# A hybrid decoder step with its tiles prepared in three waves in place of two

### What is the reference?

```python
def layer(x, ...):
    xn = rmsnorm(x, g_mix)
    z = xn @ w_in                                   # 1024 -> 2560
    xr, gate, q, k, v = jnp.split(z, ...)
    xc = causal_conv(concat([conv_prev, xr]), conv_w, conv_b)
    hs, h_last = rg_lru(xc, w_a, b_a, w_x, b_x, lru_lambda, h_prev)
    y_rnn = hs * gelu(gate)
    # windows (128,1), (512,4), (2048,16), mixed by softmax denominators
    y_attn = mix_patterns([pattern(q, k, v, w, d) for w, d in DILATED_PATTERNS])
    x = x + concat([rmsnorm(y_rnn), rmsnorm(y_attn)]) @ w_out
    return x + peer(rmsnorm(x, g_ffn), w_query, sub_keys, expert_u, expert_v)

def peer_block(xc, w_query, sub_keys, expert_u, expert_v):
    qh = (xc @ w_query).reshape(C, 8, 2, 128)
    scores = einsum('chpe,hpne->chpn', qh, sub_keys)
    s, ix = lax.top_k(scores, 16)
    ...                                             # 128 experts of 16384 for each token
    u = expert_u[eid]                               # 128 rows of 1024 for each token
    act = gelu(einsum('cd,ced->ce', xc, u))
    return einsum('ce,ced->cd', g * act, expert_v[eid])
```

### What was edited?

The early wave is tiles 0 and 1, a middle wave is tiles 2 to 4, and the late wave is tiles 5 to 7 with the sample. The middle wave's stages and its routing are interleaved with the first tokens, in a program block of their own; the rest of the tokens with the late wave follow in a second block. The middle wave loads the weights once more and goes through DRAM as the late one does. The numbers of token steps that each stage is spread over are set anew (`PROJECT_STEPS` and the others). Left out of the diff are the bodies of the two blocks, which call the stages in their order, and small edits that let a wave have only two or three tiles.

```diff
@@ -457,6 +457,7 @@
     xr, qz = (here.y, here.q) if here else (take("xr", [P, 2, T]), take("qz", [P, 2, T]))
     kT = here.k if here else take("kT_z", [P, CC, T])
     xc, gr, gi, th = (take(x, [P, T]) for x in ("xc", "gr", "gi", "th"))
+    squares = qz.rearrange("p a n -> p (a n)")[:, 0:D] if here or 2 * T >= D else take("squares", [P, D])
     k_tok = take("k_tok", [P, 2, DR])
     v_tok = here.v if here else take("v_tok", [P, 2, DR])
     xr_of = lambda t: xr[:, t if here else t % 2, :]
...
@@ -944,7 +948,7 @@
         k_of, q_of = (lambda p: kT[:, p % 2, :]), (lambda p: qT[:, p % 2, :])
         v_of = lambda p, b, h: v[:, p % 2, b, HD * h:HD * h + HD]
     logits, prob = take("logits", [P, 2, KL]), take("prob", [P, 6, KL])
-    probT = take("probT", [P, 4 * NCH, HALF])
+    probT = take("probT", [P, 4 * NCH, min(KL, HALF)])
     stat = take("stat_a", [P, 4, 8])
     held = lambda d, h: prob[:, 2 * (d % 3) + h, 0:length(d)]
     slot = lambda d, h, x: probT[:, (2 * (d % 2) + h) * NCH + x, :]
...
@@ -2079,7 +2083,7 @@
             if g == 0 and part == 0:
                 pe.wait_ge(self.xt_landed, 16 * (r + 1))
             if part == 0:
-                pe.wait_ge(self.wq_landed[g], 16 * (1 if r < WAVE else 2))
+                pe.wait_ge(self.wq_landed[g], 16 * WAVE_OF[r])
             if part == 0 and NG * r + g:
                 pe.wait_ge(self.q_kept, NG * r + g)
             last = self.nc.tensor.matmul(self.qp, self.xt[:, part, :], self.w[:, g * KC + part, :],
...
@@ -2096,7 +2100,7 @@
                 last = self.nc.tensor.transpose(self.tp[:, n, :], self.q_tok[:, n * P:(n + 1) * P], self.ident[:])
             last.then_inc(self.q_turned, 1)
         else:
-            pe.wait_ge(self.keys_landed, 16 * (1 if r < WAVE else 2))
+            pe.wait_ge(self.keys_landed, 16 * WAVE_OF[r])
             pe.wait_ge(self.qT_kept, NG * r + g + 1)
             for n in range(4):
                 last = self.nc.tensor.matmul(self.tp[:, n, :], self.qT[:, n, :], self.keyT[:, 4 * g + n, :], start=True, stop=True)
...
@@ -2314,25 +2318,28 @@
         self.wgate = dram("wgate_far", (P, 2 * CC, P))
 
 
-WAVE = 4
+WAVES = (0, 2, 5, PT + 1)
+WAVE_OF = [sum(t >= first for first in WAVES[:-1]) for t in range(PT + 1)]
 ARENA = 26400
 REGION = 25700
 LEAD = 12
-ROUTE_STEPS = 44
-PROJECT_STEPS = 108
-ATTEND_STEPS = 104
-SAMPLE_STEPS = 32
-MERGE_STEPS = 60
-ALONG_FROM = 24
+ROUTE_STEPS = 42
+PROJECT_STEPS = (44, 88)
+ATTEND_STEPS = (38, 88)
+SAMPLE_STEPS = 30
+MERGE_STEPS = (30, 44)
+ALONG_FROM = 22
 ALONG_STEPS = 40
 OPENING = 18
+ATTEND_AT = 22400
 
 
 def program(nc, a):
     c = Consts()
     far = Far(nc, c)
     still = lambda cost: Still()
-    early, late = list(range(WAVE)), list(range(WAVE, PT))
+    early, middle, late = (list(range(first, min(last, PT))) for first, last in zip(WAVES, WAVES[1:]))
+    NE = len(early)
     with ExitStack() as ctx:
         s = Shop(nc, ctx, "program")
         c.ident, c.ones = s.sb("ident", [P, P]), s.sb("ones", [P, P])
...
@@ -2351,7 +2358,7 @@
             left = s2.sem("early_left")
             kept, top = Arena(region), Arena(arena)
             weights = OutWeights(s2, a, kept.take)
-            yaT = kept.take("yaT", [P, CC, WAVE * P])
+            yaT = kept.take("yaT", [P, CC, NE * P])
             here = Resident(kept.take, early)
             masks = Masks(nc, c, far, s2, kept.take, top.take)
             first_things = Constants(nc, a, c, far, s2, kept.take, pair[1])
...
@@ -2362,9 +2369,9 @@
             projection = project(nc, a, c, far, held, Doorway(left, 0), "project_early", early, top.take, banks + pair, still,
                                  first_things, masks, weights, here)
             attention = attend(nc, a, c, far, held, Doorway(left, 1), "attend_early", early, yaT,
-                               Arena(arena, (NG * KC + 4) * HALF).take, banks + pair, still, here, masks, router.load_weights, weights)
+                               Arena(arena, ATTEND_AT).take, banks + pair, still, here, masks, router.load_weights, weights)
             merging = merge(nc, a, c, far, held, Doorway(left, 2), "merge_early", early, yaT,
-                            Arena(region, 2 * CC * D + D + 2 * CC * WAVE * P).take, banks, along, here, weights,
+                            Arena(region, 2 * CC * D + D + 2 * CC * NE * P).take, banks, along, here, weights,
                             lambda sp: router.load_tokens(sp, 0))
             block = held.enter_context(nc.Block(no_gpsimd_drain=True))
 
...
@@ -2400,9 +2407,12 @@
         tok = Tokens(nc, c, ctx, a, far, s.sem("kept"))
         router.tok = tok
         left = s.sem("left")
-        gates = [Doorway(left, k) for k in range(6)]
-        begins = list(accumulate((OPENING + ROUTE_STEPS * (WAVE - 1), PROJECT_STEPS, ATTEND_STEPS, SAMPLE_STEPS, MERGE_STEPS)))
-        assert begins[-1] + LEAD + ROUTE_STEPS * (ASKED + 1) // RSTEPS <= P * WAVE - U_SLOTS, begins
+        gates = [Doorway(left, k) for k in range(10)]
+        parts = (OPENING + ROUTE_STEPS * (NE - 1), PROJECT_STEPS[0], ATTEND_STEPS[0], MERGE_STEPS[0],
+                 LEAD + ROUTE_STEPS * len(middle), PROJECT_STEPS[1], ATTEND_STEPS[1], SAMPLE_STEPS, MERGE_STEPS[1])
+        begins = list(accumulate(parts))
+        asked = LEAD + ROUTE_STEPS * (ASKED + 1) // RSTEPS
+        assert begins[3] + asked <= P * middle[0] - U_SLOTS and begins[-1] + asked <= P * late[0] - U_SLOTS, begins
 
         def paced(k):
             return lambda cost: Pace(tok, begins[k], begins[k + 1], cost, LEAD)
...
@@ -2412,26 +2422,31 @@
                 return Pace(tok, 0, OPENING, [0] * ASKED + [1] * (RSTEPS - ASKED))
             return Pace(tok, OPENING + ROUTE_STEPS * (r - 1), OPENING + ROUTE_STEPS * r, [1] * RSTEPS)
 
+        def middle_pace(r):
+            first = begins[3] + LEAD + ROUTE_STEPS * (r - middle[0])
+            if r == middle[0]:
+                return Pace(tok, first - LEAD, first + ROUTE_STEPS, [1] * RSTEPS, LEAD)
+            return Pace(tok, first, first + ROUTE_STEPS, [1] * RSTEPS)
+
         def late_pace(r):
-            if r == WAVE:
+            if r == late[0]:
                 return Pace(tok, begins[-1], begins[-1] + LEAD + ROUTE_STEPS, [1] * RSTEPS, LEAD)
             return Pace(tok, P * (r - 1) + 16, P * (r - 1) + 16 + RSTEPS, [1] * RSTEPS)
 
         with ExitStack() as held:
-            projection = project(nc, a, c, far, held, gates[1], "project_late", late + [PT], Arena(arena).take, pair, paced(0))
+            Shop(nc, held, "middle")
             taken = Arena(arena)
-            yaT = taken.take("yaT", [P, CC, (PT - WAVE) * P + NS])
+            yaT = taken.take("yaT", [P, CC, len(middle) * P])
             room = taken.used
-            attention = attend(nc, a, c, far, held, gates[2], "attend_late", late, yaT, taken.take, pair, paced(1))
+            projection = project(nc, a, c, far, held, gates[1], "project_middle", middle, Arena(arena).take, pair, paced(0))
+            attention = attend(nc, a, c, far, held, gates[2], "attend_middle", middle, yaT, taken.take, pair, paced(1))
             taken.used = room
-            samples = attend_sample(nc, a, c, far, held, gates[3], yaT, (PT - WAVE) * P, taken.take, pair, paced(2))
-            taken.used = room
-            merging = merge(nc, a, c, far, held, gates[4], "merge_late", late + [PT], yaT, taken.take, pair, paced(3))
+            merging = merge(nc, a, c, far, held, gates[3], "merge_middle", middle, yaT, taken.take, pair, paced(2))
             block = held.enter_context(nc.Block(no_gpsimd_drain=True))
 
             @block.gpsimd
             def _(pool):
-                tok.pool_to(pool, STEPS)
+                tok.pool_to(pool, begins[4] + U_SLOTS - 1)
 
             @block.sync
             def _(sp):
```

More of the change, by code:

```diff
@@ L544, in sp_part @@
         for k in range(NT):
-            if k == 3 and not here:
+            if k == NT // 2 + 1 and not here:
                 sp.wait_ge(c_done, CC)
@@ L557, in sp_part @@
             sp.dma_start(dst, k_tok[0:rows, k % 2, :]).then_inc(k_out[k % 2], 16)
+        if NT // 2 + 1 >= NT and not here:
+            sp.wait_ge(c_done, CC)
+            sp.dma_start(far.z[0, CC - 1, :, over], xr_of(CC - 1)).then_inc(y_stored, 16)
         if sample:
@@ L644, in square @@
                 act.wait_ge(sq_done, k)
-            junk = qz.rearrange("p a n -> p (a n)")[0:size(k), 0:D]
+            junk = squares[0:size(k), :]
             nc.scalar.activation(junk, x_in[0:size(k), k % 2, :], ACT.Square,
@@ L730, in act_part @@
         for k in range(NT):
-            if k == 2:
+            if k == NT // 2:
                 root(CC - 1)
@@ L2426, in program, with _ @@
+            attention = attend(nc, a, c, far, held, gates[2], "attend_middle", middle, yaT, taken.take, pair, paced(1))
             taken.used = room
-            samples = attend_sample(nc, a, c, far, held, gates[3], yaT, (PT - WAVE) * P, taken.take, pair, paced(2))
```

(57 more changed lines are left out.)

### Where does the old version spend its time?

One profiled execution on the slowest core, in us unless ns is written; L12 is line 12 of the kernel. 1 busy time (PEld: TensorE's weight loads), 2 busy tenths in 40 slices (PEclk: granted clock), 3 DMA queues, 4 the chain that ended last, 5 costly groups with the idle time before them and its releaser, 6 DMA issues.

```text
span 3370.6 us, 28708 instructions
## 1 busy us (share of the span) xinstructions
PE 2039.1 (60%) x8758; PEld 802.2 (24%) x8758; DVE 2152.6 (64%) x5536; ACT 707.2 (21%) x1341; POOL 2070.8 (61%) x2144
## 2 busy tenths in 40 slices
PE   5989466574888577645684656435643564355443
PEld 2444232231554133311231212101200121011000
DVE  5253788987576576623464968755875677568653
ACT  2361222222233244301220211101210121011001
POOL 0200377776667666733565777777777777777774
PEclk9989787786899777866697878656866777677656
DMA  3342599999999999999999999999999999999997
GB/s 113 123 171 81 220 383 391 395 373 404 397 419 419 415 418 378 375 393 369 412 403 421 419 406 419 419 420 420 419 416 420 419 413 415 420 419 409 410 419 296
DMA packets 347556, 1251.33 MB, mean 371 GB/s; under 512 B 43258, under 2 KB 49402, under 8 KB 343052
## 3 DMA queue, kind: packets, MB, share of 16 engines
q0 software_dynamic: 304128, 1107.43, 81.8%
q1 hardware_dynamic: 43276, 142.07, 11.2%
HBM read 1219.39 MB, written 29.96 MB: 371 GB/s over the span
## 4 chain that ended last, share of the span: by engine, by line
POOL 24%; DMA 19%; DVE 17%; PE 14%; issue 12%; ACT 3%; DVEq 0%; ACTq 0%; POOLq 0%
POOL v_rows L1806 13%; POOL u_rows L1793 11%; DMA u_rows<-expert_u,idx 8%; DMA v_rows<-expert_v,idx 8%; DVE u_rows L1952 7%; PE y_acc L1878 4%; PE pair L1562 2%; PE pair L2085 1%; PE pair L599 1%; DMA arena<-cache_kT 1%; DMA arena<-cache_v_old 1%; PE pair L1030 1%; PE pair L1009 1%; DVE arena L2213 1%; DVE arena L1115 1%
## 5 line engine op out<-in xcount | busy, mean ns | idle before, releaser
L1952 DVE CUSTOM_DVE_ANT_0 u_rows<-u_rows,xb 128x1024 f32<-128x1024 f32 x1056 | 1272.2, 1215 | 589.1 <-DMA u_rows<-expert_u,idx 575.2
L1793 POOL DMA_INDIRECT u_rows<-expert_u,idx x1056 | 1017.8, 964 | 670.6 <-issue 266.1
L1878 PE MATMUL y_acc<-v_rows,w_sel 128*32 128x512 f32 x4192 | 790.5, 888 | 917.0 <-DMA v_rows<-expert_v,idx 868.1
L1806 POOL DMA_INDIRECT v_rows<-expert_v,idx x1048 | 1015.1, 969 | 472.6 <-issue 309.3
L1878 PEld LDWEIGHTS y_acc<-v_rows,w_sel 128*32 128x32 f32 x4192 | 150.0, 140 | 1411.0 <-issue 865.5
L2085 PE MATMUL pair<-arena 128*128 128x512 f32 x576 | 284.0, 629 | 0.0
L1910 ACT ACTIVATE acts<-dots 128x8 f32<-128x8 f32 x132 | 27.4, 208 | 862.0 <-DVE dots L1952 861.4
L599 PE MATMUL pair<-arena 128*128 128x272 f32 (+1 forms) x576 | 151.4, 421 | 2.0 <-DVEq L770 1.8
L2085 PEld LDWEIGHTS pair<-arena 128*128 128x128 f32 x576 | 108.6, 202 | 174.3 <-issue 174.3
L2113 PE MATMUL pair<-arena,selx 128*128 128x64 f32 x264 | 56.2, 380 | 123.7 <-DVE arena L2235 94.9
L599 PEld LDWEIGHTS pair<-arena 128*128 128x128 f32 x576 | 109.4, 192 | 51.0 <-issue 29.8
(11 more groups left out here) (297 smaller groups left out, 2466.6 us busy)
## 6 DMA issues: line engine op xcount, KB each, us to landing
u_rows<-expert_u,idx POOLq DMA_INDIRECT x1056, 10.8
v_rows<-expert_v,idx POOLq DMA_INDIRECT x1048
arena<-w_in_tiles SPq DMA_DIRECT2D x32, 512.0 KB, 5.6
arena<-w_query_by_group SPq DMA_DIRECT2D x8, 2048.0 KB, 19.9
arena<-cache_kT SPq DMA_DIRECT2D x8, 1792.0 KB, 16.1
arena<-cache_v_near SPq DMA_DIRECT2D x8, 1024.0 KB, 11.0
arena<-x_prompt SPq DMA_DIRECT2D x12, 512.0 KB, 7.4
arena<-cache_v_old SPq DMA_DIRECT2D x8, 768.0 KB, 11.9
```

Source lines behind the costliest of these rows:

```text
L1793: nc.gpsimd.indirect_dma_start(self.u_rows[:, n % U_SLOTS, :], None, a["expert_u"][0], bass.IndirectOffsetOnAxis(ap=self.idx[:, n:n + 1], ...
L1806: nc.gpsimd.indirect_dma_start(rows, None, a["expert_v"][0], bass.IndirectOffsetOnAxis(ap=self.idx[:, n:n + 1], axis=0)).then_inc(landed, 16)
L1878: last = nc.tensor.matmul(self.acc[g * BAND:(g + 1) * BAND, half:half + HALF], self.w_sel[:, b % 2, n, :], self.value_slot(TB * b + n)[0][ ...
L1952: nc.vector.tensor_tensor_reduce(out=self.u_rows[:, n % U_SLOTS, :], in0=self.u_rows[:, n % U_SLOTS, :], in1=self.xb[:, n // BAND % 2, :], ...
```

### How long did it take before?

| | |
|---|---|
| median of 3 runs | 3370.53 us (3369.62 to 3373.96) |
| span of the profiled execution | 3370.6 us |
| PE busy / DVE busy / ACT busy / POOL busy | 60% / 64% / 21% / 61% |
| bytes moved | 1251.33 MB, mean 371 GB/s |
| of these by indirect DMA (q0) | 1107.43 MB |

### What did the forecast say?

The prediction took TensorE to bound the opening and full DMA engines the token part after it. It summed 250 us before tokens and 3100 us with them to 3350 us, 0.6% faster, range 3295 to 3405 us.

### Did it help?

Slower: a run takes 2.4% more time than it did.

The change makes the kernel slower: 3454.54 us median (3448.9 to 3458.24, 4 runs) against 3372.24 us for the kernel before, timed beside it. The ratio is 1.0239 with a 95% interval of 1.0222 to 1.0255, which is 82 us.

A forecast was written before the change was run, and what follows sets the result against it.

The forecast's parts named there:

- The opening: Stretch before tokens start, up to about 375 us: 125 us off TensorE's 305.71 us, so tokens start near 250 us.
- the halved columns of projection and output product: Opening's matmuls: half of the columns removed, so about half of 85.4 + 58.0 us, 72 us.
- The bytes: DMA-bound token part: one more weight pass and tiles 2 and 3 add 36 MB, from 1207 to 1243 MB.
- The rate: Token part: a denser middle wave lowers the mean DMA rate from 403 to 401 GB/s, giving 3100 us.
- 376 GB/s: Rate read where VectorE is full, at 97.82 of 100 us; one tile more is routed at that density.
- The part with tokens: DMA-bound stretch after the opening: 2996 us before the change, 3100 us forecast after it.
- The other side: First 256 tokens: middle-wave pieces stall TensorE and VectorE, 396 GB/s, 3389 us; no own chance, slower overall 0.33.

### Why was the prediction wrong?

**The outcome and its main cause.** The kernel became 82 us slower, and 3350 us had been forecast. Tokens start 124.7 us sooner, and from the first token on the kernel takes 201 us more. The main cause is the middle wave among the first 256 tokens. Projection, attention and merge of three tiles got 112 token steps, and the wave's own work on the engines sets the length of these stages: they moved 349, 311 and 341 GB/s where undisturbed tokens move 419, which lost 90 us. With 38 steps more for them, and nothing else, the kernel took 3396 us in place of 3455 us. The second cause is the third pass over the weights: 37.6 MB more among the tokens, 90 us at 419 GB/s. The forecast had the second and priced the first at 15 us.

**The opening was right.** 125 us had been estimated, 72 us of them from the halved columns of projection and output product and the rest as a share of the other work, without a row for it. The first dot product moved from 384.3 to 259.6 us, and the halved products fell from 85.4 to 46.0 and from 58.0 to 30.0 us. That the other 53 us came out is a good guess.

**The bytes were right.** 36 MB more had been forecast for the part with tokens. With 121 GB/s over the first 384.3 us and 152 GB/s over the first 259.6 us, 46.5 and 39.5 MB lie ahead of the first token, so 1204.9 and 1242.4 MB come after it, about 37.6 MB more.

**The rate was the step that failed.** "So I take 401 GB/s in place of 403" priced the density of the middle wave at 15 us. The measured rate is 1242.4 MB in 3187.4 us, 390 GB/s. The forecast took 376 GB/s, seen where VectorE was full with routing, for the worst that density does. But routing is not what became dense: it has 42 steps per tile in place of 44. The projection went from 108 steps for four tiles and the sample to 44 for three, and TensorE became what it waits for: once the wave's matmuls had begun, TensorE was busy 134 of 139 us and the rate was 325 GB/s. With half of its matmuls left out the kernel took 3420 us, 34 us less, and the rate of that stage rose from 349 to 414 GB/s.

The rows to ask were TensorE's, in the trace of before: those of the projection in the opening (beside the 85.4 us of L599) and those of the tokens over the whole span.

```profile
L599 PE MATMUL pair<-arena 128*128 128x512 f32 x64 | 27.8, 591 | 0.0
L619 PE MATMUL bank<-arena 128*128 128x512 f32 x48 | 21.1, 591 | 0.0
L619 PE MATMUL pair<-arena 128*128 128x512 f32 x16 | 7.0, 592 | 0.0
L1878 PE MATMUL y_acc<-v_rows,w_sel 128*32 128x512 f32 x4192 | 790.5, 888 | 917.0 <-DMA v_rows<-expert_v,idx 868.1
L1845 PE MATMUL xb<-xn_tile,selx 128*128 128x512 f32 (+1 forms) x132 | 75.6, 700 | 1.7 <-DMA xn_tile<-x_norm 1.7
L1888 PE MATMUL xb<-sums,rep 128*32 128x512 f32 x132 | 72.6, 677 | 0.8 <-ACT sums L1915 0.8
```

The projection of four tiles took some 141 us of matmuls, so three tiles need about 106. A token costs TensorE 0.89 us (938.7 us over 1,056 tokens). The first 12 of the 44 steps hold no matmul of the wave, so 32 steps, 80 us at the pace, had to hold 106 us of the wave and 28 us of their tokens, 134 us. This estimate was to be had before the run; 134 us were measured in that part of the stage, which is closer than such an estimate deserves.

**The size of the miss.** The part with tokens was forecast to grow by 104 us (from 2996 to 3100) and grew by 201. Of these, 90 us are the bytes at 419 GB/s. The other 112 us are time lost below that rate: 111 us over the token part of before, 222 us over that of the changed kernel. The sum had 15 us for them. 90 of the 112 lie in the three middle stages, which took 449 us for 150.6 MB, 360 us at 419 GB/s. Spread over 240 steps in a version with a later middle wave, the same stages of three tiles lost 6 us. Some 24 us more lie in the routing between the tokens, and 5 us at the end of the kernel, while the smaller late wave gave back a few. The cut into two program blocks is no large part of it: made alone in the kernel before it cost 12.5 us, of which its trace places 4 at the cut, and in the changed kernel the 88 tokens around the cut ran at 415 GB/s.

**The other side was named and mispriced.** The prediction's strongest case against itself was this mechanism: pieces of the middle wave stalling TensorE and VectorE among the first tokens, with 396 GB/s and 3389 us. The mechanism was right; it measured 390 GB/s and 3455 us, and should have been the forecast.

**Why no three-wave schedule here wins.** When the wave isn't dense its bytes cost. With waves of tiles 0-2, 3-5 and the rest, the middle stages ran at 410 to 419 GB/s, and halving the columns of their weights (9.4 MB) saved about 20 us, as 9.4 MB at 419 GB/s would. That version took 3412 us: its opening is 61 us shorter than before, while 30 MB more cost 72 us at that rate, and the rest is the cut, stages and routing between tokens.

**What stays open.** Why the version with nothing but the cut ends 11 us later, counted from its last ten tokens on; and whether attention, at 311 GB/s with no engine over 63% busy, is held by its two PSUM banks or by the order of its pieces among those of the tokens. For attention and merge the runs show what steps are worth, but no run took work away from them.

### What carries over to other kernels?

When background work is woven in program order between the steps of a transfer-bound loop, two times are floors for each stretch: its bytes with the loop's at the full rate, and its engine work with the loop's on the busiest engine. Ask for both in the part of the stage in which the background work really runs. Over the whole dense projection the floors were 157 us of bytes and 154 us of TensorE, and the stage took 188, because its first 49 us held almost none of the wave's matmuls and the rest held all of them. Floors are not a price either: the dense attention took 133 us where its bytes needed 99 and no engine was busy for more than 84, so a chain between engines needs room of its own. Moving a wave into a shorter stretch changes what holds, and a mean rate of the whole loop hides it. Spread over 240 steps three stages lost 6 us, and squeezed into 112 they lost 90, most of what a shorter opening had saved.

### What did the runs show of the hardware?

Loading half of the partitions saved no transfer time. With 64 of 128 partitions of w_in and w_query (9.4 MB less) the kernel took 3395 us, against 3396 us with all of them; with half of the columns of all 128 partitions, the same 9.4 MB less, it lost 19 to 26 us in a version in which the transfers were full. In one and the same schedule the kernel took 3455 us with all loads, 3456 us without half of the partitions and 3441 us without half of the columns. During the half load of w_query the rate was 188 to 270 GB/s with about 420 just before and behind it, at an unchanged busy share. The Trainium skill (page "SBUF — State Buffer", section "Door 1: The DMA port swizzle") says that the bandwidth of a transfer depends on how many of the 16 ports of SBUF its partitions reach, and that partitions 0 to 63 reach eight of them. The trace agrees in the factor of two, and adds that the gathers of other queues don't fill the gap.

The busy share of the DMA engines is therefore no measure of room. In the middle projection with 62 token steps it read 1.02 at 412 GB/s with full loads, and 1.03 at 381 GB/s with half of the partitions, as this stretch shows:

```profile
429.90:626.70 196.80, 162.56 (x617) 75.77 (x616) 112.14 (x217) 66.65 (x100) 118.13 (x123) 0.88 1.03 381
```

The page "Perfetto Trace Analysis" of the Trainium skill, section "Identifying the Most-Contended Engine", warns that with 16 engines occupancy is misleading for DMA; the trace agrees, with a rate 31 GB/s lower at the same share.
